# A two-block transformer step on one core: value, context-key and output projections by pairs of column tiles in seven block products

## The edit

Two neighbouring column tiles, 512 columns, are now one product with 256 rows by 1024 by 512 columns. Rows, depth and columns are halved, and the product is built from seven block products (128 rows by 512 by 256 columns, four matmuls each) in the place of eight. Sums and differences of the row blocks are made once per row source by VectorE (`rows_fold`), those of the weight blocks by four VectorE operations for each pair of tiles, in place in the ring (`weights_fold`). Partial products are copied out by ScalarE (`folded`) and combined by VectorE. This is done for gkc, rkc (context rows only), gv0, gv1, rv0, rv1 (both sources) and ao0, ao1. The gq tiles move ahead between the gk tiles; z sums stand in pairs before gk0, gq0, gk1, gq1, and Exp and Ln run once over two of them. The table `wlr` is loaded later, to another place. In the ao stage the transposes stand after the first pair, and inside xq0, two and two.

```diff
-    for j in range(4):
-        sums.append(f"z{j}0")
-        tile(f"{PROJ[j]}", f"z{j}1", f"{PROJ[j][:2]}c{PROJ[j][2]}")
...
+    for i, name in enumerate(("gk0", "gq0", "gk1", "gq1")):
+        sums.extend([f"z{i}0", f"z{i}1"])
+        tile(name)
+        if name[1] == "k":
+            freed[-1] = ("gkc.3",)
+    folded("gkc")
+    for p in range(2):
+        folded(f"gv{p}")
+        freed.extend([(f"gv{p}.3",)] * 2)
... TensorE
+                product(2, lambda h, f, k: h[:, k, 0:128], w0[:, 0:4, :], True).then_inc(part_ready, 1)
+                pe.wait_ge(rows_folded, FOLDED_ROWS[name])
+                product(0, lambda h, f, k: f[:, 3, k, :], w1[:, 4:8, :], True).then_inc(part_ready, 1)
+                pe.wait_ge(part_taken, part + 1)
+                product(2, lambda h, f, k: h[:, 4 + k, 0:128], w0[:, 4:8, :], False).then_inc(part_ready, 1)
+                pe.wait_ge(part_taken, part + 2)
+                pe.wait_ge(weights_folded, fold + 1)
+                product(0, lambda h, f, k: f[:, 0, k, :], w0[:, 0:4, :], False).then_inc(sum_ready, 1)
+                pe.wait_ge(weights_folded, fold + 3)
+                product(1, lambda h, f, k: f[:, 1, k, :], w1[:, 4:8, :], True).then_inc(sum_ready, 1)
+                pe.wait_ge(part_taken, part + 3)
+                product(2, lambda h, f, k: f[:, 2, k, :], w1[:, 0:4, :], True).then_inc(sum_ready, 1)
+                pe.wait_ge(weights_folded, fold + 4)
+                product(3, lambda h, f, k: h[:, 4 + k, 128:256], w0[:, 4:8, :], True).then_inc(sum_ready, 1)
... ScalarE
-                act.activation(spt[:, n % 2, :], spt[:, n % 2, :], ACT.Exp, scale=-1.0).then_inc(act_step, 1)
+                act.activation(spt, spt, ACT.Exp, scale=-1.0).then_inc(act_step, 1)
... VectorE
+            def rows_fold(h, f, halves):
+                for k, z in halves:
+                    W(dve.tensor_tensor(f[:, 0, k:z, :], h[:, k:z, 128:256], h[:, 4 + k:4 + z, 128:256], ALU.add))
+                    dve.tensor_tensor(f[:, 2, k:z, :], h[:, k:z, 0:128], h[:, k:z, 128:256], ALU.subtract)
+                    W(dve.tensor_tensor(f[:, 1, k:z, :], f[:, 0, k:z, :], h[:, k:z, 0:128], ALU.subtract))
+                    ins = dve.tensor_tensor(f[:, 3, k:z, :], h[:, 4 + k:4 + z, 0:128], f[:, 1, k:z, :], ALU.subtract)
+                ins.then_inc(rows_folded, 1)
+            def weights_fold(name, w0, w1):
+                at, part, fold = folded_at(name)
+                b11, b21, b12, b22 = w0[:, 0:4, :], w0[:, 4:8, :], w1[:, 0:4, :], w1[:, 4:8, :]
+                dve.wait_ge(part_ready, part + 1)
+                dve.tensor_tensor(b11, b12, b11, ALU.subtract).then_inc(weights_folded, 1)
+                dve.tensor_tensor(b12, b22, b12, ALU.subtract).then_inc(weights_folded, 1)
+                dve.wait_ge(part_ready, part + 2)
+                dve.wait_ge(weights_folded, fold + 2)
+                dve.tensor_tensor(b22, b22, b11, ALU.subtract).then_inc(weights_folded, 1)
+                dve.wait_ge(part_ready, part + 3)
+                dve.wait_ge(weights_folded, fold + 3)
+                dve.tensor_tensor(b21, b22, b21, ALU.subtract).then_inc(weights_folded, 1)
... VectorE, folded(): four waits on sum_ready, five operations for each row source, sum_taken by 1, 2, 1
... TensorE, second output projection
-            for j in range(4):
-                token_rows(f"ao{j}", tile(), oT2)
-                if j >= 1:
-                    pe.wait_ge(sum_taken, NO[f"ao{j - 1}"] + 1)
-                    if j == 3:
-                        raw_turned("xq", 0)
-                    turn_raw(j - 1, bank[4 + 2 * ((j - 1) % 2)], bank[5 + 2 * ((j - 1) % 2)])
+            folded("ao0", tile(), tile(), [(oT2, folds_o)])
+            pe.wait_ge(sum_taken, NO["ao0.3"] + 1)
+            for k in range(2):
+                turn_raw(k, bank[4 + 2 * k], bank[5 + 2 * k])
+            folded("ao1", tile(), tile(), [(oT2, folds_o)])
...
```

More of the change, by code:

```diff
@@ L168, in plan, with folded @@
     tile("lr")
-    for j in range(4):
-        sums.append(f"z{j}0")
-        tile(f"{PROJ[j]}", f"z{j}1", f"{PROJ[j][:2]}c{PROJ[j][2]}")
-    for j in range(2, 4):
-        tile(f"gv{j}", f"gvc{j}")
+    def folded(name):
+        sums.extend(f"{name}.{n}" for n in range(4))
+    for i, name in enumerate(("gk0", "gq0", "gk1", "gq1")):
[7 more added lines that the diff above has]
+        freed.extend([(f"gv{p}.3",)] * 2)
     sums.extend(f"e{d}{s}" for d in range(2) for s in range(2))
     for j in range(2):
-        tile(f"gq{j}")
-    for j in range(2):
-        tile(f"rk{j}", f"rkc{j}")
-    for j in range(4):
-        tile(f"rv{j}", f"rvc{j}")
+        tile(f"rk{j}")
+        freed[-1] = ("rkc.3",)
+    folded("rkc")
+    for p in range(2):
+        folded(f"rv{p}")
+        freed.extend([(f"rv{p}.3",)] * 2)
     for j in range(2):
@@ L220, in plan @@
     sums.append("hT3")
-    for j in range(4):
-        tile(f"ao{j}")
+    for p in range(2):
+        folded(f"ao{p}")
+        freed.extend([(f"ao{p}.3",)] * 2)
     for j in range(2):
@@ L230, in plan @@
     freed.extend(("ffo", j + 1) for j in range(16))
+    freed = [f if len(f) == 2 else ("sum", sums.index(f[0]) + 1) for f in freed]
     return sums, freed, moe_at, moe_sums
@@ L235 @@
 NO = {name: n for n, name in enumerate(SUMS)}
+FOLDED_ROWS = {"gkc": 1, "gv0": 2, "gv1": 2, "rkc": 2, "rv0": 2, "rv1": 2, "ao0": 4, "ao1": 4}
+FOLDED = [name[:-2] for name in SUMS if name.endswith(".0")]
 X_AT = NO["xkT1"] + 1
@@ L497, in program, with folded_at @@
         STEPS = 12
+        def folded_at(name):
+            return NO[name + ".0"], 3 * FOLDED.index(name), 4 * FOLDED.index(name)
         def turn_no(m):
@@ L601, in _ @@
             pool.memset(sc32, 0.0).then_inc(sc_zero, 1)
-            pool.wait_ge(sc_zero, 1)
+            pool.wait_ge(squares, 2)
+            pool.wait_ge(raw_ready, 4)
             pool.memset(lrT[64:65, :], 1.0).then_inc(lr_ones, 1)
@@ L780, in _ @@
-            for j in range(2, 4):
-                copy(f"gv{j}", gv[:, :, TC * j:TC * j + TC])
-                copy(f"gvc{j}", gvc[:, :, TC * j:TC * j + TC])
+            for i in range(4):
+                if i:
+                    act.wait_ge(la_ready, 2 * i)
+                for d in range(2):
+                    b = take(f"z{i}{d}")
+                    act.activation(spt[:, d, :], b[:, :], ACT.Abs).then_inc(act_step, 1)
+                    act.wait_ge(act_step, step.one())
+                    act.activation(la[:, i, d, :], b[:, :], ACT.Relu, scale=-1.0).then_inc(sum_taken, 1)
+                    taken.one()
+                act.activation(spt, spt, ACT.Exp, scale=-1.0).then_inc(act_step, 1)
+                act.wait_ge(act_step, step.one())
+                act.activation(spt, spt, ACT.Ln, bias=1.0).then_inc(act_step, 1)
+                step.one()
+                j = i // 2
+                if i % 2 == 0:
+                    copy(f"gk{j}", gk[:, 2 * j:2 * j + 2, :])
+                else:
+                    copy(f"gq{j}", gq[:, 2 * j:2 * j + 2, :], scale=DK ** -0.5)
@@ new lines, in folded @@
+            def folded(name, parts, firsts):
+                at, part, _ = folded_at(name)
+                act.wait_ge(sum_taken, at)
+                for n in range(3):
+                    act.wait_ge(part_ready, part + n + 1)
+                    for c, (p, first) in enumerate(zip(parts, firsts)):
+                        b = bank[4 * c + (at + (2, 0, 2)[n]) % NB][:, 0:256]
+                        ins = act.activation((p[:, 0, :], p[:, 1, :], first)[n], b, ACT.Copy)
+                    ins.then_inc(part_taken, 1)
+                for _ in range(4):
+                    taken.one()
@@ L783, in _ @@
+            folded("gkc", [parts_c], [gkc[:, 0, 0:256]])
+            for p in range(2):
+                folded(f"gv{p}", [parts_l, parts_c], [v[:, 0, 512 * p:512 * p + 256] for v in (gv, gvc)])
             act.wait_ge(la_ready, 8)
+            act.wait_ge(sum_taken, taken.n)
             for d in range(2):
@@ L789, in _ @@
             for j in range(2):
-                copy(f"gq{j}", gq[:, 2 * j:2 * j + 2, :], scale=DK ** -0.5)
-            for j in range(2):
                 copy(f"rk{j}", rqk[:, 2 * j:2 * j + 2, 1, :])
[L793 to L796, removed]
+            folded("rkc", [parts_c], [rkc[:, 0, 0:256]])
+            for p in range(2):
+                folded(f"rv{p}", [parts_l, parts_c], [v[:, 0, 512 * p:512 * p + 256] for v in (rv, rvc)])
+            act.wait_ge(sum_taken, taken.n)
             for j in range(2):
@@ L1181, in _ @@
             preload(ACT.Sqrt)
-            for j in range(4):
-                taken.one()
             def chunk_squares(k):
-                act.wait_ge(sum_taken, NO[f"ao{k}"] + 1)
                 for i in range(NT):
                     piece_squares(hlat[:, i, 256 * k:256 * k + 256], tm[1][:, 256 * i:256 * i + 256], sp[:, i, k:k + 1])
+            folded("ao0", [parts_o], [parts_o[:, 3, :]])
+            act.wait_ge(sum_taken, NO["ao0.3"] + 1)
```

(150 more changed lines are left out.)

67 lines of the change are left out of this document (25 added, 42 removed).

## What the kernel has to compute

```python
(gq, gk, gv, gg, glr_f, glr_b, rq, rk, rv, rg, m_gla, m_ret) = split_columns(h @ w_in)
...
hc = modulate(rmsnorm(h_ctx, norm_mix[layer]), csh1, csc1)
c_gla, c_ret, c_mg, c_mr, ctx_states = mixer_heads(hc, *mix_args, zero_states, None)
hl = modulate(rmsnorm(h_lat, norm_mix[layer]), sh1, sc1)
l_gla, l_ret, l_mg, l_mr, _ = mixer_heads(hl, *mix_args, ctx_states, (rows, cols))
...
return o @ w_out          # second block: [256, 1024] @ [1024, 1024]
```

## Where the time went without the edit

| | before |
|---|---|
| median of three | 1274.51 us |
| the profiled execution's own time | 1277.15 us |
| its span in the profile | 1275.0 us |
| TensorE busy | 1199.1 us (94%) |
| VectorE busy | 331.9 us (26%) |
| ScalarE busy | 335.0 us (26%) |
| mean granted TensorE clock | 0.975 |
| share of TensorE in the chain that ended last | 88% |

### One profiled run, no edit

One profiled execution on the slowest core, in us unless ns is written; L12 is line 12 of the kernel. 1 busy time (PEld: TensorE's weight loads), 2 busy tenths in 40 slices (PEclk: granted clock), 3 DMA queues, 4 the chain that ended last, 5 costly groups with the idle time before them and its releaser, 6 DMA issues.

```text
span 1275.0 us, 16560 instructions
## 1 busy us (share of the span) xinstructions
PE 1199.1 (94%) x6852; PEld 893.6 (70%) x6852; DVE 331.9 (26%) x879; ACT 335.0 (26%) x741; POOL 30.5 (2%) x54
## 2 busy tenths in 40 slices
PE   6899999999999989999999999889768979999997
PEld 5678888888887868876555555467646847887443
DVE  1200000003322131240111111125783132224545
ACT  2367110025422230032111112243465141000000
POOL 0000000000000002000000000014000000000000
PEclk9899999999999999989999999989879989999999
DMA  9921222122226784447999999424200404444530
GB/s 363 420 112 66 94 86 85 66 100 99 99 99 248 318 358 147 186 179 278 404 425 421 411 422 405 199 99 138 95 1 22 144 34 134 163 149 152 179 147 33
DMA packets 34362, 241.68 MB, mean 190 GB/s; under 512 B 3898, under 2 KB 4282, under 8 KB 6012
## 3 DMA queue, kind: packets, MB, share of 16 engines
q1 hardware_dynamic: 32640, 233.85, 47.3%
q10 hardware_dynamic: 1020, 4.06, 0.8%
q0 software_dynamic: 640, 2.90, 0.6%
HBM read 239.74 MB, written 1.05 MB: 189 GB/s over the span
## 4 chain that ended last, share of the span: by engine, by line
PE 88%; DVE 4%; ACT 3%; DMA 2%; issue 1%; SPq 0%; DVEq 0%; ACTq 0%
PE bank L1286 23%; PE bank L1277 21%; PE bank L1638 9%; PE bank L1976 6%; PE bank L1661 4%; PE bank L1600 3%; PE bank L1609 3%; DMA ring<-in_stream 2%; PE bank L1316 2%; PE bank L1336 1%; PE bank L1948 1%; PE bank L1510 1%; PE bank L1458 1%; PE bank L1513 1%; PE bank L1991 1%
## 5 line engine op out<-in xcount | busy, mean ns | idle before, releaser
L1277 PE MATMUL bank<-arena,ring 128*128 128x256 f32 x736 | 159.3, 379 | 0.0
L1277 PEld LDWEIGHTS bank<-arena,ring 128*128 128x128 f32 x736 | 139.8, 190 | 19.0
L673 ACT ACTIVATE arena<-bank 128x512 f32<-128x512 f32 x92 | 54.2, 598 | 337.8 <-PE bank L1277 211.3
L1286 PE MATMUL bank<-ring,arena 128*128 128x256 f32 x544 | 123.2, 387 | 6.3 <-DMA ring<-in_stream 3.4
L1286 PEld LDWEIGHTS bank<-ring,arena 128*128 128x128 f32 x544 | 104.7, 194 | 22.7 <-DMA ring<-in_stream 3.9
L1286 PE MATMUL bank<-ring,hTl 128*128 128x256 f32 x512 | 113.4, 380 | 0.0
L1277 PE MATMUL bank<-hTl,ring 128*128 128x256 f32 x512 | 112.6, 379 | 0.0
L1277 PEld LDWEIGHTS bank<-hTl,ring 128*128 128x128 f32 x512 | 97.0, 190 | 16.1 <-issue 3.4
L1286 PEld LDWEIGHTS bank<-ring,hTl 128*128 128x128 f32 x512 | 96.9, 190 | 15.2 <-issue 2.3
L1286 PE MATMUL bank<-ring,hTc 128*128 128x256 f32 x384 | 84.8, 379 | 0.0
L1286 PEld LDWEIGHTS bank<-ring,hTc 128*128 128x128 f32 x384 | 72.9, 190 | 11.7 <-issue 1.9
(11 more groups left out here) (467 smaller groups left out, 1510.0 us busy)
## 6 DMA issues: line engine op xcount, KB each, us to landing
ring<-in_stream SPq DMA_DIRECT2D x163, 1024.0 KB, 5.4
arena<-in_stream SPq DMA_DIRECT2D x38, 1024.0 KB, 9.4
hTl<-in_stream SPq DMA_DIRECT2D x9, 1024.0 KB, 8.1
hTc<-in_stream SPq DMA_DIRECT2D x9, 1024.0 KB, 10.0
consts<-in_consts ACTq DMA_DIRECT2D x1, 2697.0 KB, 13.2
arena<-in_mem SPq DMA_DIRECT2D x1, 1024.0 KB, 8.2
arena<-in_x SPq DMA_DIRECT2D x1, 1024.0 KB, 23.6
arena<-in_ctx SPq DMA_DIRECT2D x1, 1024.0 KB, 26.5
```

What stands on the lines that cost most here:

```text
L673: act.activation(dst, b[:, :].rearrange("p (a b) -> p a b", b=two), func, scale=scale).then_inc(sum_taken, 1)
L1277: mm = pe.matmul(b[:, 256 * n:256 * n + 256], w[:, k, 128 * n:128 * n + 128], h[:, k, :], start=(k == 0), stop=(k == KD - 1))
L1286: mm = pe.matmul(b[:, 256 * i:256 * i + 256], h[:, k, 128 * i:128 * i + 128], w[:, k, :], start=(k == 0), stop=(k == KD - 1))
```

## On the chip

Faster: a run takes 1.3% less time than it did.

The changed kernel takes 1258.29 us, the median of four executions (1255.66 to 1261.57), beside 1274.64 us for the kernel before (four, 1274.25 to 1274.79). The ratio is 0.9868, 95% interval 0.985 to 0.9885: 16.4 us faster. Two later sets of the same kernel gave 0.9858 (0.9831 to 0.9885) and 0.9868 (0.9851 to 0.9885).

The account below looks back on a forecast made before the run. TensorE was taken to bound both changed stages, busy 20.00 of 20 us. From 1274.5 us, 20.7 for 48 matmuls was subtracted and 3 for waits added, giving 1257 us, range 1253.5 to 1262.5.

Parts of the forecast that it names:

- The cause of the gain: Twelve products in the projections and ao stage: 48 matmuls go at 0.432 us, 20.7 us, all on the path.
- The price of a matmul: TensorE in the changed stages: one sum of 16 matmuls takes 6.91 us, so a matmul costs 0.432 us.
- The added operations hide: Block products: three weight sums of 1.23 us end 3.9 us after product one; product five wants them after 5.2 us.
- ScalarE in the z stage: Per pair of z, ScalarE's chain needs 8.7 us by TensorE's 8.6: even, with banks for slack.
- The waits: Ao stage and handoffs to the e sums: TensorE waits were counted as 3 us back.
- the term of 1 us: Ao stage: TensorE waits 1 us for the transposed chunks within xq0.
- the 0.8 for the sums e: Handoffs to the e sums: forecast only as a little, the remaining 0.8 of the 3 us back.
- The strongest other side: All 56 handoffs between block products stall TensorE 0.4 us, 22 us in all, ending at 1276 us; chance of slower 0.04.

## Review

### Why the prediction was right

**The cause of the gain.** TensorE sets the pace, and the change takes 48 of its matmuls away at 0.432 us each, 20.7 us. With four matmuls put back for each row source of a pair (results unused), and all else left as changed, the kernel took 1279.19 us, 1.0017 of the kernel before (1.0002 to 1.0033), 20.3 us above the changed kernel's 1258.91. The first projections then lasted 205.49 us, as in the kernel before (205.51). That is the main cause, and the only gain: the paired Exp and Ln, the earlier gq tiles and the new loading together were worth nothing. Whether the new order could do without the pairing was not tried.

**The price of a matmul.** The forecast had 0.432 us. It was read from one sum to the next (6.91 us for 16 matmuls), not from the mean of a record (0.379 us), two of which make one matmul and overlap. The first projections have 40 matmuls fewer and became 17.28 us shorter, 0.432 each. (The Trainium skill, "FP8 and Floating Point Precision", section TensorE Precision Notes, counts four passes for a true float32 product. An estimate from that is 4 x 256 columns at 2.4 GHz, 0.427 us, and the trace's 0.432 agrees.)

**The added operations hide.** The forecast set three weight sums of 1.23 us, which start behind the first block product, against the 5.2 us until the fifth, which needs the third of them. In the trace the third ended at 105.08 us and the fifth block product began at 106.38, 1.3 us later. With the weight sums done over one column of 256 alone the projections lasted 188.22 us as against 188.23. VectorE has 75.6 us more work in the whole program, 57.8 of them with the second output projection put back as it was, and these cost TensorE nothing.

**ScalarE in the z stage.** The chain of Abs, Relu, two table loads, Exp, Ln and a wait for VectorE's additions was forecast at 8.7 us a pair of z, level with TensorE's 8.6, with banks for slack. That was close, though one term of ScalarE's own work, the copy of the feature sum (0.60 us), was not in the sum. The copy does not lengthen the chain, since it runs beside the additions. Timelines of ScalarE and VectorE in the changed kernel, one pair to the next:

```profile
83.34 0.60 ACT L784 ACTIVATE arena<-bank 128x512 f32<-128x512 f32 x1 [0.32 <-PE bank L1480]
...
85.70 1.28 ACT L788 ACT_TABLE_LOAD   x1
87.00 1.06 ACT L788 ACTIVATE arena<-arena 128x1024 f32<-128x1024 f32 x1
88.07 1.28 ACT L790 ACT_TABLE_LOAD   x1
89.37 1.06 ACT L790 ACTIVATE arena<-arena 128x1024 f32<-128x1024 f32 x1
90.53 1.29 DVE L2203 TENSOR_TENSOR arena<-arena 128x512 f32<-128x512 f32 x2 [4.68 <-ACT arena L790]
91.05 0.60 ACT L691 ACTIVATE arena<-bank 128x512 f32<-128x512 f32 x1 [0.62 <-PE bank L1308]
91.97 0.60 ACT L784 ACTIVATE arena<-bank 128x512 f32<-128x512 f32 x1 [0.32 <-PE bank L1480]
```

From one Abs (83.34) to the next (91.97) pass 8.63 us, and TensorE sets this period. ScalarE idled 0.62 and 0.32 us of it, but it could hardly have gone faster: the next Abs also waits for VectorE's additions, which ended at 90.53 + 1.29 = 91.82, 0.15 us before it. So the chain took 8.5 us of 8.63, where 8.7 were forecast. It cost TensorE nothing, and it had at most 0.15 us to spare in a period.

**The waits.** Three us were forecast back: 0.5 for the row sums at the start of the second output projection, 0.7 for the last addition of its first pair, 1 for the transposed chunks inside the next projection, and a little (the remaining 0.8) at the sums e after the value tiles. The second output projection has 8 matmuls fewer, 3.46 us, and became 1.72 us shorter, so it gives back 1.74 us. Nothing comes at the sums e. TensorE and VectorE in the changed kernel:

```profile
963.92 1.99 PE L1335 MATMUL bank<-ring,arena 128*128 128x256 f32 x8 [0.72 <-ACT arena L1174]
...
965.70 0.42 DVE L2127 TENSOR_TENSOR arena<-arena 128x256 f32<-128x256 f32 x1
...
966.18 10.63 PE L1335 MATMUL bank<-ring,arena 128*128 128x256 f32 x48 [0.27 <-DVE arena L2127]
...
976.85 0.42 DVE L2869 TENSOR_TENSOR arena<-arena,bank 128x256 f32<-128x256 f32 x1 [0.31 <-PE bank L1335]
...
977.32 1.09 PE L1367 MATMUL bank<-consts,arena 128*128 128x128 f32 x8 [0.51 <-DVE arena L2869]
...
995.06 3.70 PE L1380 MATMUL bank<-ring,arena 128*128 128x256 f32 x16 [0.23 <-ACT arena L949]
```

In this stage block product one starts at 963.92 and lasts 1.73, so product two, at 966.18, waited 0.53 us for the last row sum. The next six end at 966.18 + 6 x 1.727 = 976.54, and the transposes start at 977.32 after the last addition: 0.78 us. The eight records of the second transposes, from 993.79, take 8 x 0.108 = 0.86 us, so the chunks at 995.06 waited 0.41. Together these are 1.72 us, where 2.2 were forecast for the three; the term of 1 us was too large, and so was the 0.8 for the sums e, which measured 0.

**The sum.** Forecast were 20.7 - 3 = 17.7 us net and 1257 us. The two stages are 19.0 us shorter in every trace of the changed kernel, and the medians of three sets fell by 16.4, 17.1 and 17.5 us. The remaining 1.5 to 2.6 us cannot be laid to one stretch of the program: the untouched parts of the program summed to 1033.1 and 1033.7 us in two traces of the kernel before, and to 1036.6, 1034.7 and 1030.7 in three of the changed one, which shows neither a fixed cost nor its absence. The granted clock points to where they went. The changed kernel's 12 executions had a mean clock of 0.9747 over their spans (1256.3 us on average), and 36 of the kernel before had 0.9762 (1274.2 us). By an estimate from these figures the changed kernel spent 2.9 us more at the lower level, which is half of the upper one. That would cost it 1.5 us, and the spans, 18.0 us apart, would be 19.4 apart at equal clock. Whether the change or chance made that difference of clock is open. Part of the agreement with 1257 is therefore luck, of two small errors that cancel: 1.3 us too many waits counted, and some 2 us less in the medians than in the two stages, which the forecast had not thought of.

**The strongest other side.** The rival was a stall of 0.4 us at each of 56 handoffs between block products, 22 us in all. It did not come. In the 188.2 us of projections no handoff shows a gap. In the second output projection the second block product waited 0.53 us, and the transposes behind the first pair 0.78, both counted above.

### What to carry to other kernels

Where TensorE is full and VectorE idle, as in these projections, a product over two tiles in seven block products is worth one matmul in eight, if the operands can wait: set the products that need no weight sums first (here one and three, with a product of row sums between), and count the weight sums against the product that wants them. Count the copies of partial products too. With one row source the weight sums of 1.23 us left 1.3 us of slack and the first copy 1.1 us; two sources have twice the products for the same weight sums. An engine that still idles may have nothing to spare: ScalarE's 0.9 us of idle time beside the z products hid a chain with 0.15 us left. At the edge of a stage, where something waits for the whole result, the seven products cost time: in the second output projection half of the 3.46 us went to waits for the row sums (0.53), the last addition (0.78) and the transposed chunks (0.41). Price a float32 matmul by the distance between starts, not by the mean of a record.

### What the runs showed of the hardware that was not expected

One and the same program moved by 5 us between executions: the kernel before took 1273.62 to 1279.11 us in one set of 13, though its first four agreed to 0.5 us. The full stages repeated to 0.02 us (205.51 and 205.51, 188.23, 188.22 and 188.22), so the movement lies elsewhere, and it goes with the time that TensorE's granted clock stood at the lower of its two levels (1.2 and 2.4 GHz). The start, before the first z, took 65.63 us at a mean clock of 0.95, 64.89 and 65.19 at 0.97, and 62.56 to 63.19 at 1.00. The stretch with routing, experts and attention took 706.6 to 707.2 us with 44.4 us at the lower level, 707.1 to 709.6 with 47.8, and 710.8 with 51.2. The tail took 260.9 or 261.0 us with some 12 us at the lower level and 263.0 with 16.3. In the tail the effect is seen on the work itself: the same 24 records took 10.57 us when they began at the upper level and 12.13 when they began at the lower. In the start weight tiles set the pace too: TensorE waited 3.4 us for one in the trace with 65.63 us and 1.5 in the second trace of the same kernel. Which of the two came first there is not shown. A difference of 2 us is read from stages cut at landmarks here, not from medians.
